# Expert units beside G with 512-column matmuls, 46 instead of 38 of them, and new orders around G, the merge and the selection

### Which function is being tuned?

```python
q = (xb @ w_q).reshape(tb, PEER_HEADS, 2, PEER_DKEY // 2)
s = jnp.einsum('thpd,hpnd->thpn', q, sub_keys)
sv, si = lax.top_k(s, k)                                  # 16 of 128 keys, two sides
cand = (sv[:, :, 0, :, None] + sv[:, :, 1, None, :]).reshape(tb, PEER_HEADS, k * k)
cand_idx = (si[:, :, 0, :, None] * PEER_NKEYS + si[:, :, 1, None, :]).reshape(...)
top_v, top_i = lax.top_k(cand, k)
experts = jnp.take_along_axis(cand_idx, top_i, axis=-1)
g = jax.nn.softmax(top_v, axis=-1)
a = jax.nn.gelu(jnp.einsum('td,thkd->thk', xb, u[experts]), approximate=False)
return jnp.einsum('thk,thkd->td', (g * a).astype(xb.dtype), v[experts])
```

### What does the change do?

Units beside G are computed as the late units are: rounded tokens and their remainders as one matmul of 512 columns into two PSUM banks for each unit, whose two halves ScalarE copies (`early_halves`), VectorE adds (`early_sum`) and ScalarE puts through the Gelu (`early_gelu`), each some steps later in the order. There are 46 of them instead of 38, in two buffers; they have four banks, and G has three instead of four. VectorE sums G ahead of its comparisons. G's last two groups are finished ahead of the last early unit. In the merge, VectorE works in PSUM and ScalarE rounds from there; remainders of b_diff and w_out go to GpSimd. Seven more matmuls stand behind the query's output projection. In the selection, some small operands lie in PSUM.

```diff
-POOL_SHARE = dict(..., b_diff=0, w_out=0, early=-4, early_G=1, ...)
+POOL_SHARE = dict(..., b_diff=1, w_out=1, w_out_last=0, early=-4, early_G=1, ...)
-EARLY_BESIDE_G = 38
+EARLY_BESIDE_G = 46
-    early=(22528, 23040, 23552, 52288),
+    early=(22528, 23040, 23552, 52288, 50304),
-GELU_LATER = 4
+COPY_LATER, SUM_LATER, GELU_LATER = 5, 6, 8
     if u < EARLY_BESIDE_SELECT:
         return u % 3, u // 3
-    return 3, u - EARLY_BESIDE_SELECT
+    return 3 + (u - EARLY_BESIDE_SELECT) % 2, (u - EARLY_BESIDE_SELECT) // 2
...
# TensorE
-            def unit_panel(u, ready):
+            def unit_panel(u, ready, among=range(8)):
...
-                whole(token_panel(("w_out", j), merged_T, [merged_lo.at(c // 2) for c in range(DC)], j == 1))
+                whole(token_panel(("w_out", j), merged_T, [freed(("b_diff", c // 2)) for c in range(DC)], j == 1))
...
             gate_row("g2")
+            bank = take("fill3")
+            for i in range(N_FILL // 2):
+                ins = e.matmul(bank[:, :].rearrange("p (c t) -> p c t", c=2), act_T.hi[:, 0, 0:P], act_T.hi[:, 2:4, :], start=True, stop=True)
...
-            u_banks, G_banks = idle_banks[0:3], idle_banks[3:7]
+            u_banks, G_banks = idle_banks[0:4], idle_banks[4:7]
...
-                        early_panel = feature_panel(("uT", n), act_T, h2, u_banks)
+                        early_panel = unit_panel(n, h2, u_banks)
# ScalarE
-                e.activation(merged_T.hi[:, 2 * j:2 * j + 2, :], merged[:, 2 * j:2 * j + 2, :], ACT.Copy)...
+                e.activation(merged_T.hi[:, 2 * j:2 * j + 2, :], by_chunk(psum(("b_diff", j))[:, :]), ACT.Copy)...
...
+            def early_halves(u):
+                b, nth = early_slot(u)
+                act.wait_ge(early_stored[b], 16 * nth)
+                for j in range(2):
+                    act.wait_ge(*full(("uT", u), j))
+                    e.activation(early_buf[b][:, j * T:(j + 1) * T], psum(("uT", u), j)[:, T:2 * T], ACT.Copy).then_inc(*early_left.inc(u, j))
+            def early_gelu(u):
+                b, nth = early_slot(u)
+                for j in range(2):
+                    act.wait_ge(*freed(("uT", u), j))
+                e.activation(early_buf[b], early_buf[b], ACT.Gelu).then_inc(*act_self.inc())
+                act.wait_ge(*act_self.at())
+                e.dma_start(parked_units[u], early_buf[b]).then_inc(early_stored[b], 16)
...
             for at in range(len(order) + GELU_LATER):
                 if at < len(order) and order[at][0] == "u":
                     hi_until(("uT", order[at][1]), order[at][2], 1)
                 elif at < len(order) and order[at][0] == "G":
                     q = order[at][1]
                     if q >= HOT_BUFS:
                         G_rounded(q - HOT_BUFS)
                     act.wait_ge(*hot_eq.at(q))
...
-                if at >= GELU_LATER:
-                    what, n, b = order[at - GELU_LATER]
-                    if what == "u" and b == 1:
-                        early_out(n)
-            G_rounded(N_G - 2)
-            hi_until(("uT", UNIT_ORDER[1]), None, 0)
-            G_rounded(N_G - 1)
+                if at == len(order):
+                    for q in (N_G - 2, N_G - 1):
+                        G_rounded(q)
+                    hi_until(("uT", UNIT_ORDER[1]), None, 0)
+                for later, do in ((COPY_LATER, early_halves), (GELU_LATER, early_gelu)):
+                    if 0 <= at - later < len(order):
+                        what, n, b = order[at - later]
+                        if what == "u" and b == 1:
+                            do(n)
# VectorE
-                e.tensor_tensor(gb, by_chunk(psum(("b_diff", j))[:, :]), gb, ALU.mult).then_inc(*gives(("b_diff", j)))
-                e.tensor_tensor(m, m, gb, ALU.add).then_inc(*merged_sum.inc(j))
-                e.tensor_tensor(to.lo, m, to.hi.bitcast(F32), ALU.subtract).then_inc(*merged_lo.inc(j))
+                own(e.tensor_tensor(bank, bank, gb, ALU.mult))
+                e.tensor_tensor(bank, bank, m, ALU.add).then_inc(*merged_sum.inc(j))
+                e.tensor_tensor(to.lo, bank, to.hi.bitcast(F32), ALU.subtract).then_inc(*gives(("b_diff", j)))
...
+                e.tensor_tensor(flat_rank, ti, each(nought, NT), ALU.add)
-                own(e.tensor_tensor(ab[:, h, :, 1, :], ti, each(two, NT), ALU.logical_shift_right))
+                own(e.tensor_tensor(narrow_row, ti, each(two, NT), ALU.logical_shift_right))
...
+            def early_sum(u):
+                for j in range(2):
+                    v = early_buf[early_slot(u)[0]][:, j * T:(j + 1) * T]
+                    dve.wait_ge(*early_left.at(u, j))
+                    e.tensor_tensor(v, psum(("uT", u), j)[:, 0:T], v, ALU.add).then_inc(*gives(("uT", u), j))
...
-                    hot_equal(n)
                     if n >= HOT_BUFS:
                         G_sum(n - HOT_BUFS)
+                    hot_equal(n)
                     hot_left(n)
-            G_sum(N_G - 2)
+                if at == len(order):
+                    for q in (N_G - 2, N_G - 1):
+                        G_sum(q)
+                if at >= SUM_LATER:
+                    what, n, b = order[at - SUM_LATER]
+                    if what == "u" and b == 1 and n > EARLY_BESIDE_SELECT:
+                        early_sum(n)
             lo_until(("uT", UNIT_ORDER[1]), None, 0)
-            G_sum(N_G - 1)
```

More of the change, by code:

```diff
@@ L67 @@
 SLOT = 2 * BLOCK
-POOL_SHARE = dict(lat=0, d=0, uq=0, ukv=0, gate=0, b_mla=0, b_diff=0, w_out=0, early=-4, early_G=1, ctx_in2=1, w_gate=0, w_up=0, down=0, wq=1)
+POOL_SHARE = dict(lat=0, d=0, uq=0, ukv=0, gate=0, b_mla=0, b_diff=1, w_out=1, w_out_last=0, early=-4, early_G=1, ctx_in2=1, w_gate=0, w_up=0, down=0, wq=1)
 AHEAD = 3
@@ L326, in build @@
                     kind = "early" if b.key[1] < EARLY_BESIDE_SELECT else "early_G"
+                if b.key == ("w_out", 1):
+                    kind = "w_out_last"
                 share = POOL_SHARE.get(kind, 4)
@@ L405, in build @@
         unit_gelu = Events(sem("unit_gelu"), [(u,) for u in UNIT_ORDER if u >= EARLY])
-        merged_sum, merged_lo = (Events(sem(n), [(j,) for j in range(4)]) for n in ("merged_sum", "merged_lo"))
+        merged_sum = Events(sem("merged_sum"), [(j,) for j in range(4)])
         ada_done = Events(sem("ada_done"), ADA_STEPS)
@@ L427, in build @@
         ctx_in, mid_g_in = sem("ctx_in"), sem("mid_g_in")
-        early_stored = [sem(f"early{i}_stored") for i in range(4)]
+        early_stored = [sem(f"early{i}_stored") for i in range(5)]
+        early_left = Events(sem("early_left"), [(u, j) for u in range(EARLY_BESIDE_SELECT, EARLY) for j in range(2)])
         hid_in = [sem(f"hid{i}_in") for i in range(HID_BUFS)]
@@ L667, in feature_panel @@
                 give(key)
-            def unit_panel(u, ready):
+            def unit_panel(u, ready, among=range(8)):
                 key = ("uT", u)
-                bank = [take(key, j) for j in range(2)]
+                bank = [take(key, j, among=among) for j in range(2)]
                 k0 = 0
@@ L959, in tensor_program @@
             gate_row("g2")
+            bank = take("fill3")
+            for i in range(N_FILL // 2):
+                ins = e.matmul(bank[:, :].rearrange("p (c t) -> p c t", c=2), act_T.hi[:, 0, 0:P], act_T.hi[:, 2:4, :], start=True, stop=True)
+                if i >= N_FILL // 2 - 2:
+                    ins.then_inc(*(fills("fill3") if i == N_FILL // 2 - 2 else gives("fill3")))
+            give("fill3")
             norm_turns("peer")
@@ L1209, in scalar_program @@
                 act.wait_ge(*merged_sum.at(j))
-                e.activation(merged_T.hi[:, 2 * j:2 * j + 2, :], merged[:, 2 * j:2 * j + 2, :], ACT.Copy).then_inc(*hi_out.inc("merged", j))
+                e.activation(merged_T.hi[:, 2 * j:2 * j + 2, :], by_chunk(psum(("b_diff", j))[:, :]), ACT.Copy).then_inc(*hi_out.inc("merged", j))
             for j in range(2):
@@ L1712, in vector_program @@
                 m, to = merged[:, 2 * j:2 * j + 2, :], merged_T.part(2 * j, 2)
+                bank = by_chunk(psum(("b_diff", j))[:, :])
                 dve.wait_ge(*full(("b_diff", j)))
-                e.tensor_tensor(gb, by_chunk(psum(("b_diff", j))[:, :]), gb, ALU.mult).then_inc(*gives(("b_diff", j)))
-                dve.wait_ge(*freed(("b_diff", j)))
+                own(e.tensor_tensor(bank, bank, gb, ALU.mult))
                 dve.wait_ge(*freed(("b_mla", j)))
-                e.tensor_tensor(m, m, gb, ALU.add).then_inc(*merged_sum.inc(j))
+                e.tensor_tensor(bank, bank, m, ALU.add).then_inc(*merged_sum.inc(j))
                 dve.wait_ge(*hi_out.at("merged", j))
-                e.tensor_tensor(to.lo, m, to.hi.bitcast(F32), ALU.subtract).then_inc(*merged_lo.inc(j))
+                e.tensor_tensor(to.lo, bank, to.hi.bitcast(F32), ALU.subtract).then_inc(*gives(("b_diff", j)))
             for j in range(2):
@@ L1908, in vector_program @@
```

(24 more changed lines are left out.)

### Where does the old version spend its time?

How to read it: one execution, slowest core, us unless ns; L and a number is a source line. 1 busy time by engine, 2 the same in 40 slices (tenths; PEclk the granted TensorE clock), 3 DMA queues, 4 the chain that set the end, 5 groups by cost and what they waited for, 6 DMA issues and landing times.

```text
span 1379.6 us, 21759 instructions
## 1 busy us (share of the span) xinstructions
PE 1347.5 (98%) x8507; PEld 1212.3 (88%) x8507; DVE 1011.4 (73%) x1823; ACT 753.9 (55%) x1201; POOL 468.1 (34%) x267
## 2 busy tenths in 40 slices
PE   9999999999999999999999999998999999999996
PEld 7898889999988778899899999997888888888885
DVE  6676686888867775699968888877676666666665
ACT  6455745444656454544467777765444445445443
POOL 2530000000024102689787777752222222222221
PEclk9999999999999999999999999999999999999999
DMA  7653256879868634367776666665666766776665
GB/s 251 175 151 107 77 168 231 288 261 321 290 238 288 222 143 159 118 199 231 208 209 194 194 201 201 198 207 189 209 229 216 240 208 215 227 229 229 201 232 193
DMA packets 195222, 287.76 MB, mean 209 GB/s; under 512 B 9728, under 2 KB 121088, under 8 KB 194864
## 3 DMA queue, kind: packets, MB, share of 16 engines
q1 hardware_dynamic: 187088, 270.65, 61.4%
q10 hardware_dynamic: 7632, 14.48, 2.8%
q0 software_dynamic: 400, 1.25, 0.3%
HBM read 270.86 MB, written 15.47 MB: 208 GB/s over the span
## 4 chain that ended last, share of the span: by engine, by line
PE 80%; DVE 12%; ACT 3%; DMA 2%; POOL 1%; issue 1%; DVEq 0%; ACTq 0%
PE bank L716 19%; PE bank L654 19%; PE bank L659 10%; PE bank L721 10%; PE bank L627 6%; PE bank L681 4%; PE bank L631 3%; PE bank L1017 2%; PE bank L686 2%; DVE sb_lo L1439 1%; ACT sb_hi L1052 1%; PE bank L931 1%; PE bank L950 1%; POOL sb_lo L2088 1%; DVE sb_in_row L1932 1%
## 5 line engine op out<-in xcount | busy, mean ns | idle before, releaser
L2088 POOL TENSOR_TENSOR sb_lo<-sb_raw,sb_hi 128x1024 fp32r<-128x1024 f32 (+1 forms) x165 | 394.9, 2404 | 575.6 <-ACT sb_hi L1052 575.6
L1052 ACT ACTIVATE sb_hi<-sb_raw 128x1024 fp32r<-128x1024 f32 (+2 forms) x428 | 440.9, 1045 | 206.5 <-DMA sb_raw<-w_in 45.4
L1439 DVE TENSOR_TENSOR sb_lo<-sb_raw,sb_hi 128x1024 fp32r<-128x1024 f32 (+2 forms) x263 | 353.0, 1359 | 151.8 <-ACT sb_hi L1052 150.0
L654 PE MATMUL bank<-sb_act,sb_hi 128*128 128x256 f32 x2784 | 364.6, 284 | 2.2 <-ACT sb_hi L1052 1.2
L654 PEld LDWEIGHTS bank<-sb_act,sb_hi 128*128 128x128 f32 x2784 | 346.9, 192 | 3.9 <-ACT sb_hi L1052 1.4
L716 PE MATMUL bank<-sb_hi,sb_hid_hi 128*128 128x512 f32 x600 | 233.9, 390 | 3.2 <-DVE sb_hid_lo L1740 2.2
L716 PE MATMUL bank<-sb_hi,sb_hid_lo 128*128 128x512 f32 x600 | 233.8, 390 | 0.0
L659 PE MATMUL bank<-sb_act,sb_lo 128*128 128x256 f32 x1392 | 195.9, 283 | 2.7 <-POOL sb_lo L2088 2.7
L659 PEld LDWEIGHTS bank<-sb_act,sb_lo 128*128 128x128 f32 x1392 | 179.5, 192 | 3.7 <-POOL sb_lo L2088 3.7
L721 PE MATMUL bank<-sb_lo,sb_hid_hi 128*128 128x512 f32 x600 | 161.1, 389 | 0.0
L716 PEld LDWEIGHTS bank<-sb_hi,sb_hid_hi 128*128 128x128 f32 x600 | 112.7, 188 | 26.4 <-DVE sb_hid_lo L1740 2.6
(11 more groups left out here) (346 smaller groups left out, 1559.9 us busy)
## 6 DMA issues: line engine op xcount, KB each, us to landing
sb_raw<-peer_uT SPq DMA_DIRECT2D x128, 512.0 KB, 4.1
sb_raw<-peer_v SPq DMA_DIRECT2D x128, 512.0 KB, 4.5
sb_raw<-w_in SPq DMA_DIRECT2D x52, 512.0 KB, 4.6
sb_ada_w<-ada_wT SPq DMA_DIRECT2D x48, 512.0 KB, 6.3
parked_units<-sb_early ACTq DMA_DIRECT2D x49, 256.0 KB, 4.2
sb_hid<-parked_units SPq DMA_DIRECT2D x49, 256.0 KB, 2.7
sb_raw<-w_gate SPq DMA_DIRECT2D x22, 512.0 KB, 4.5
sb_raw<-w_up SPq DMA_DIRECT2D x22, 512.0 KB, 4.7
```

The lines of the kernel that those rows point to most:

```text
L654: e.matmul(bank[:, j * T:(j + 1) * T], hi[:, k, j * P:(j + 1) * P], part[:, k0 + k, :], start=i == first_i and j == 0 and k == 0 and part ...
L1052: e.activation(flat_of(i, "hi"), flat_of(i, "raw"), ACT.Copy).then_inc(hi_done[i % R], 1)
L1439: e.tensor_tensor(flat_of(i, "lo"), flat_of(i, "raw"), flat_of(i, "hi").bitcast(F32), ALU.subtract).then_inc(lo_done[i % R], 1)
L2088: e.tensor_tensor(flat_of(i, "lo"), flat_of(i, "raw"), flat_of(i, "hi").bitcast(F32), ALU.subtract).then_inc(lo_done[i % R], 1)
```

### What were the times without the change?

| what | before |
|---|---|
| time, median of 3 runs | 1379.73 us |
| the profiled execution: its own time, its span | 1381.42 us, 1379.6 us |
| busy: TensorE, VectorE, ScalarE, GpSimd | 1347.5, 1011.4, 753.9, 468.1 us |
| 740 to 900 us (beside G), 160 us: the same four | 160.0, 134.4, 121.9, 115.7 us |
| beside G, one step of the chain: 16 matmuls, 8 matmuls, 4 of G | 1.92 + 0.96 + 0.48 us |
| G's first and last matmul start at | 707.7 and 928.4 us |
| TensorE waits, 90 to 260 us: for VectorE's line 1536, for ScalarE's line 1052 | 2.8, 1.8 us |
| TensorE waits, 500 to 705 us: for GpSimd's line 2088, VectorE's line 1516, ScalarE's line 1052 | 2.7, 2.3, 1.2 us |
| TensorE waits, 900 to 950 us: for VectorE's line 1740, ScalarE's line 1052 | 2.2, 1.0 us |

### What was expected?

The prediction took ScalarE to become the limit beside G in place of TensorE. Its terms were 1379.7 - 8 (512-column matmuls) - 4 (waits taken back) + 79 (ScalarE's excess) = 1447 us, range 1422 to 1472.

### Did it help?

Slower: a run takes 5.2% more time than it did.

The changed kernel takes 1452.49 us (median of 4 runs, 1451.94 to 1453.64) against 1379.68 us of the kernel before beside it: ratio 1.0523, 95% interval 1.0508 to 1.0538. It is slower by 73 us.

The account below looks back on a forecast made before the run.

Parts of the forecast that it names:

- ScalarE's wait: Beside G, after each rounding ScalarE stands still for VectorE's sums and comparison: 1.6 to 1.75 us a group, before 0.34.
- ScalarE's loop: Beside G, ScalarE's work for one group, 3.63 us, and with the wait 5.25 to 5.4 us.
- small waits: Beside G, said only that they may add to ScalarE's excess of 74 to 83 us; no size given.
- The excess over TensorE's need of 4.12 us a group: Beside G, ScalarE exceeds TensorE's need by 1.15 to 1.3 us over 64 groups: 74 to 83 us, summed as 79.
- The gain of 512-column matmuls: Units beside G: 16 matmuls become 8, taking 1.81 us instead of 1.92; 0.11 us a block, 8 us over 76 blocks.
- the other parts of the change together: Gains of 8 us from 512-column matmuls beside G and 4 us in merge, end of G, query and decoding orders.
- The 4 us that the prediction took back: Merge, end of G, query and decoding orders: TensorE waits 1.8, 3.2 and about 4 us; 4 us of it taken back.
- The prediction's way to a faster kernel: Beside G, ScalarE's lead hides the wait, TensorE stays the limit, only gains remain: 1367 us; chance of faster 0.10.
- The rival that the trace suggested: Raised after measuring: beside G, unit matmuls wait for PSUM banks that VectorE's unit sums return late; 50.9 us, no chance given.

### Why was the prediction right?

The main cause of the slowdown is the order of two steps on VectorE. In the changed kernel it sums an older group of G before it compares for the next one. The sum needs ScalarE's rounding of that older group, and ScalarE's next step after the rounding is to wait for that very comparison. So ScalarE stands still while VectorE finishes its sums and does the comparison, in nearly all of the 64 groups (62 waits, 106.2 us). With only those two steps exchanged back, the changed kernel took 1392.8 us instead of 1452.5; with only those two steps exchanged in the kernel before, that one took 1444.2 us instead of 1381.3. The one edit is worth 60 us in one kernel and 63 in the other. A third run left VectorE's order as changed and gave ScalarE a weight rounding to do between its rounding of G and its wait: 1406.9 us, 46 less.

**ScalarE's wait, forecast at 1.6 to 1.75 us a group, measured 1.72 us** (63.6 us over 37 groups). It could be read off the kernel before by adding the rows of what comes between: 0.45 us for a sum, 1.23 us for the comparison.

**ScalarE's loop, forecast at 5.25 to 5.4 us a group, measured 5.42** over the whole stretch and about 5.3 in its middle. Two errors cancelled in it, and that is luck. The work was added up from the rows of single instructions, to 3.63 us a group. The same rows give 135.8 us in 200 us of the changed kernel (760 to 960 us, 37.5 groups), 3.62 a group; but instructions of ScalarE that follow each other overlap, and the engine was busy only 126.0 us there, 3.36 a group. The other error is small waits that I had only named, above all for its own Gelu ahead of the store (about 0.3 us a group).

**The excess over TensorE's need of 4.12 us a group, forecast at 79 us, measured 82 us**: 341.7 us between the first and last comparison, less 63 x 4.12. The prediction put all of it to the exchanged steps. With the comparison put back first the stretch takes 280.6 us, so about 61 us are theirs and 21 us stay without them.

**The gain of 512-column matmuls, forecast at 8 us, lowers TensorE's need, and could not show in the time** while ScalarE set the pace. With the comparison put back first, a block takes 1.84 + 0.95 us in the chain instead of 1.92 + 0.96: 0.09 us, about 7 us for the old 76 blocks. Even then the kernel stays 11 us above the one before (1392.8 against 1381.3 us), as a group takes 4.45 us there, where the prediction without the new wait would have had TensorE set the pace and 1367 us. So about 60 of the 73 us are shown to be the exchange's; the other parts of the change together, forecast at 12 us of gain, cost about 11, and that the total came within 6 us of the forecast is luck in this part. The chain of waits of that run between the first and the last comparison has loads of unit weights at 12% and copies and sums of units, beside TensorE at about 69%. That ScalarE and the loads now set part of the pace is read from that trace; no run was made to test it.

**The 4 us that the prediction took back in the merge, the query, the selection and the end of G were about 2.6 us**: 0.3 us up to the first comparison and 2.3 us behind the last, after the moved units are taken off. Up to the first comparison, three parts nearly cancel. The merge gave 2.4 us (the first Silu of the feed-forward part starts at 221.3 instead of 223.7 us), and the lead was about 2.7 us at the last attention matmul. The query then lost about 4.5 us, which was not forecast: the first matmul on the keys starts 1.8 us later than before. The selection gave 2.1 us back. The query's first matmul waited 5.0 us for VectorE's copy of the gate row, behind the seven added matmuls, and then ran at half the clock. The first half of its operands was ready at 554.2 us and it started at 558.3; in the kernel before it started right behind that half (557.4 and 557.6 us). The program takes one PSUM bank more for the added matmuls, and the banks go round, so the query's first product falls on a bank that the gate row still held; this is read from program and trace, and no run tested it.

**The prediction's way to a faster kernel, that ScalarE's lead would hide the wait, did not come about** (1.72 us of wait a group). By the two programs a lead does not help: the rounding that the sum waits for is ScalarE's own step just ahead of its wait, so the gap stays however early ScalarE gets there.

**The rival that the trace suggested fell too.** In the changed kernel TensorE waited 50.9 us for PSUM banks that VectorE's unit sums give back. With those sums two steps sooner the time was 1461.0 us, and TensorE waited 56.3 us for banks of G instead. The Trainium skill's rule on repeated gaps ("Perfetto Trace Analysis", section "Optimization Strategy") says that they can mean too little buffer space; here the gaps were of that kind to look at, and yet with the same buffers and the comparison put back first, 50.9 us of them became 8.4.

### What carries over to other kernels?

Before exchanging two steps on one engine, look at the other engine's program: if step A waits for the partner's last step, and the partner's next step waits for step B, then A ahead of B makes both stand still once in every round, and neither's busy share warns of it. Add up one round of the partner, its work and the new wait, and compare it with what the limiting engine needs for a round. Take that work from the engine's busy time as a whole, as rows of single instructions can overlap (135.8 against 126.0 us here). When a stall appears on the engine that used to limit, follow it one step further than the wait view names: where it stalls shows which buffer or operand ran short first, not who is slow.

### What did the runs show of the hardware?

Some of the short waits cost TensorE its clock as well. At 706 to 710 us of the changed kernel, behind a wait of 2.64 us, the granted clock was 0.50 of full speed, which is 1.2 of 2.4 GHz. Behind a wait of 2.73 us that ended at 734.4 us it stayed at 1.00 (the last two lines), so waits of about the same length went with either clock:

```profile
702.00:706.00 4.00, 1.96 (x13) 1.60 (x11) 2.16 (x4) 3.52 (x7) 3.94 (x2) 0.99 0.73 217
706.00:710.00 4.00, 3.40 (x8) 2.75 (x9) 0.50 (x2) 0.75 (x3) 2.37 (x1) 0.50 0.34 112
...
714.00:718.00 4.00, 2.80 (x19) 2.41 (x18) 2.87 (x5) 2.47 (x6) 0.12 (x1) 1.00 0.46 139
...
730.00:734.00 4.00, 1.70 (x14) 1.46 (x12) 3.44 (x7) 2.32 (x7) 1.88 (x2) 1.00 0.71 222
734.00:738.00 4.00, 3.56 (x21) 3.24 (x22) 3.59 (x9) 2.14 (x7) 2.29 (x1) 1.00 0.07 24
```

Pieces of the chain of waits from two places of the same kernel, the first behind the wait of 5.0 us in the query:

```profile
558.29 3.75 PE bank L657 x16
...
706.61 3.75 PE bank L684 x8
```

Sixteen matmuls of 256 columns took 3.75 us instead of 1.92, and eight of 512 columns 3.75 instead of 1.81 to 1.84. The seven matmuls that were added behind the query's output projection left a wait of 0.71 us behind them, and the next 16 small matmuls ran at a granted clock of 1.00, in 1.94 us; in the kernel before, behind a wait of 2.33 us, the same 16 ran at 0.51, in 3.59 us. The clock was lost all the same in the 5.0 us that came next. The Trainium skill, "TensorE: Matmul & The Clock Gate", section "What's actually happening", gives two states of the clock, 1.2 and 2.4 GHz. The trace agrees (3.75 against 1.84 us): the mean of 0.91 from 700 to 740 us of the changed kernel is a mix of stretches at 0.50 and 1.00.
